# The shifted copies for a causal convolution, issued by SyncE instead of ScalarE

## What was changed

SyncE waits for the gated tile, issues its four copies, waits for them to land and issues the next chunk. ScalarE issues none of them.

```diff
-        def shifted_copies(eng, m, shifts):
+        def shifted_copies(eng, m):
             eng.wait_ge(u_done, m + 1)
             if m >= STACK_RING:
                 eng.wait_ge(pe_conv, m - STACK_RING + 1)
-            for s in shifts:
+            for s in range(SHIFTS):
                 eng.dma_start(STACK[m % STACK_RING][s * QUARTER:(s + 1) * QUARTER],
                               U[m % U_RING][:, s:s + STK]).then_inc(stack_landed[m % STACK_RING], 16)
...
             for m in range(KT):
+                shifted_copies(sp, m)
                 sp.wait_ge(*stacked(m))
                 for _ in range(BEHIND_STACK[m]):
                     chunk(c)
...
             for m in range(KT):
                 gate(m)
-                shifted_copies(act, m, range(SHIFTS))
                 if m == LN_FIRST + LAG:
```

## What the kernel has to compute

```python
def conformer_conv(x, norm_g, w_in, b_in, dw, dw_b, ln_g, ln_b, w_out, b_out):
    h = rms_norm(x, norm_g)
    u = h @ w_in + b_in                        # 1024 -> 2048
    a, gate = jnp.split(u, 2, axis=-1)
    u = a * jax.nn.sigmoid(gate)
    u = lax.conv_general_dilated(              # depthwise, causal, 31 taps
        u, dw[:, None, :], window_strides=(1,), padding=[(CONV_WIDTH - 1, 0)], ...) + dw_b
    u = jax.nn.silu(layer_norm(u, ln_g, ln_b))
    return u @ w_out + b_out

for i in range(2):
    x = x + (conformer_conv if i == 0 else swa_sink_attention)(x, ...)
    x = x + jnp.square(jax.nn.relu(rms_norm(x, g) @ w_up)) @ w_down
```

## Baseline

| what | value |
|---|---|
| median of 3 runs | 363.63 us |
| profiled execution | 362.43 us, span 360.6 us on the slowest core |
| spans of the cores | 358.8 to 360.6 us, granted clock 0.998 to 1.000 |
| TensorE matmuls busy | 341.6 us (95%) |
| VectorE, ScalarE, GpSimd busy | 165.9, 131.1, 81.3 us |
| queue 1 (SyncE) | 90.85 MB, 76.5% of the 16 DMA engines' span |
| queue 10 (ScalarE) | 4.81 MB, 5.9% |

### Profiler output for the unedited kernel

One profiled execution on the slowest core, in us unless ns is written; L12 is line 12 of the kernel. 1 busy time (PEld: TensorE's weight loads), 2 busy tenths in 40 slices (PEclk: granted clock), 3 DMA queues, 4 the chain that ended last, 5 costly groups with the idle time before them and its releaser, 6 DMA issues.

```text
span 360.6 us, 5889 instructions; the slowest of 8 cores (358.8 to 360.6 us)
## 1 busy us (share of the span) xinstructions
PE 341.6 (95%) x2428; PEld 279.8 (78%) x2428; DVE 165.9 (46%) x274; ACT 131.1 (36%) x222; POOL 81.3 (23%) x91
## 2 busy tenths in 40 slices
PE   0999999999999999999999999999998889999995
PEld 0998888887998999999999999999963633333331
DVE  1452211123565899889797656575227700101000
ACT  2221000015654666665665464634123611311000
POOL 0045333336200487434446000000020000000000
PEclk9999999999999999999999999999999999999999
DMA  7945888515997799999998658584999999999991
GB/s 152 336 140 139 164 274 269 184 57 159 300 337 284 260 319 328 323 352 337 274 367 262 237 215 254 200 259 183 321 333 343 332 343 334 336 335 343 334 300 35
DMA packets 20091, 96.06 MB, mean 266 GB/s; under 512 B 2352, under 2 KB 8416, under 8 KB 9312
## 3 DMA queue, kind: packets, MB, share of 16 engines
q1 hardware_dynamic: 13936, 90.85, 76.5%
q10 hardware_dynamic: 6096, 4.81, 5.9%
q0 software_dynamic: 32, 0.02, 0.0%
HBM read 91.78 MB, written 0.29 MB: 255 GB/s over the span
## 4 chain that ended last, share of the span: by engine, by line
PE 82%; DVE 7%; DMA 4%; ACT 3%; ACTq 2%; issue 1%; POOL 0%; SPq 0%; DVEq 0%
PE bank L419 27%; PE bank L430 18%; PE bank L397 15%; PE bank L421 12%; PE bank L442 5%; DMA stack<-glu 2%; DMA w_raw_in_hi<-in_w_all 2%; ACTq L336 2%; DVE w_lo L845 1%; ACT w_hi L672 1%; PE bank L592 1%; DVE glu L886 1%; PE bank L636 1%; DVE probs L1028 1%; PE bank L610 1%
## 5 line engine op out<-in xcount | busy, mean ns | idle before, releaser
L845 DVE TENSOR_TENSOR w_lo<-w_raw,w_hi 128x1024 fp32r<-128x1024 f32 x64 | 80.8, 1289 | 23.6 <-ACT w_hi L672 23.6
L419 PE MATMUL bank<-operand,w_hi 128*128 128x384 f32 x256 | 73.9, 363 | 0.7 <-DVE operand L930 0.7
L419 PE MATMUL bank<-hidden,w_hi 128*128 128x384 f32 x256 | 73.5, 360 | 0.0
L672 ACT ACTIVATE w_hi<-w_raw 128x2048 fp32r<-128x2048 f32 x32 | 61.1, 1911 | 17.4 <-PE bank L421 17.3
L421 PE MATMUL bank<-hidden,w_lo 128*128 128x192 f32 x256 | 64.3, 251 | 0.0
L421 PE MATMUL bank<-operand,w_lo 128*128 128x192 f32 x256 | 63.9, 250 | 0.0
L421 PEld LDWEIGHTS bank<-hidden,w_lo 128*128 128x128 f32 x256 | 49.0, 191 | 0.0
L421 PEld LDWEIGHTS bank<-operand,w_lo 128*128 128x128 f32 x256 | 48.8, 191 | 0.0
L419 PEld LDWEIGHTS bank<-operand,w_hi 128*128 128x128 f32 x256 | 48.0, 187 | 1.0 <-DVE operand L930 1.0
L419 PEld LDWEIGHTS bank<-hidden,w_hi 128*128 128x128 f32 x256 | 48.1, 188 | 0.0
L1120 POOL TENSOR_TENSOR hidden<-relu_squared,hidden 128x192 fp32r<-128x192 f32 x32 | 32.9, 1038 | 60.1 <-ACT hidden L727 60.1
(11 more groups left out here) (181 smaller groups left out, 370.5 us busy)
## 6 DMA issues: line engine op xcount, KB each, us to landing
w_raw<-in_w_all SPq DMA_DIRECT2D x65, 1024.0 KB, 11.8
w_raw_in_lo<-in_w_all SPq DMA_DIRECT2D x9, 1024.0 KB, 16.1
w_raw_in_hi<-in_w_all SPq DMA_DIRECT2D x8, 1024.0 KB, 14.1
stack<-glu ACTq DMA_DIRECT2D x32, 110.0 KB, 3.5
w_raw_in_residual<-in_w_all SPq DMA_DIRECT2D x2, 1024.0 KB, 22.8
w_raw_in_hi<-in_w_all SPq DMA_DIRECT2D x4, 256.0 KB, 7.4
residual<-in_x_t SPq DMA_DIRECT2D x4, 222.0 KB, 7.5
squares<-bias_scratch ACTq DMA_DIRECT2D x2, 384.0 KB, 12.0
```

The costliest lines, as they stand in the source:

```text
L419: pe.matmul(bank[:, 0:2 * W], wh[:, kk, js], operand.rearrange("p h t -> p (h t)"), start=start, stop=False)
L672: act.activation(hi_of(c)[:], raw(c)[:], ACT.Copy).then_inc(w_hi_done, 1)
L845: ins = dve.tensor_tensor(out=lo_of(c)[:, cols], in0=raw(c)[:, cols], in1=hi_of(c)[:, cols].bitcast(F32), op=ALU.subtract)
```

## Timing with the edit

The kernel now needs 2.6% more time.

The changed kernel takes 372.13 us (median of 10 runs, 370.77 to 384.45), the kernel before in the same sessions 363.34 us. The ratio is 1.0256, with a 95% interval from 1.023 to 1.0282: slower by 2.6%, outside the range that was forecast.

What follows compares the result with a forecast made beforehand. The prediction took TensorE to bound the stage. It counted 0.6 us gained at stack 1 and about 1 us lost at the first two or three taps, and forecast 364.2 us, between 362.4 and 369.0 us.

Steps and rivals of the forecast that it cites:

- TensorE bounds the stage, and the best gain is 0.6 us: Stage of the change: TensorE alternates taps and products, 9.03 us a round; only its 0.6 us wait for stack 1 can go.
- A turn is about 7.5 us: SyncE, per stack: chunk 0.33, issues 2.5, landing 3.5 us, 6.3 in all; 9.5 behind a whole chunk, mostly overlapped, so 7.5.
- Under 9.03 us a turn, the stacks stay ahead of their taps: SyncE against TensorE: a turn of about 7.5 us is under TensorE's 9.03 us round, so stacks land before their taps.
- About 1 us lost at the first two or three taps: TensorE's first two or three taps in the stage: the new order, with copies behind a chunk, costs about 1 us.
- Five or six turns of 10.1 us add 6 us: 369.8 us: Strongest way to slower: stacks behind chunks take 7.30 us, turns exceed TensorE's round by 1.1 us; slower by over 2%: 0.13.

## Afterwards

### Why the prediction was wrong

It forecast 364.2 us, with 84% on a time within 2% of the kernel before; the changed kernel took 372.13 us, 2.56% above it.

**The cause, as measured.** A stack is the four shifted copies of one gated tile; TensorE's taps, the matmuls of the convolution, need it whole. On SyncE the copies of a tile may start only when the previous tile's copies have landed and a 1 MB chunk of weights has been issued ahead of them. This turn took 9.5 us on the slowest core, the products and taps of a tile 8.95. The copies of tile 6 were issued at 77.1 us and not at 68.0, and TensorE stood idle for 6.3 us before their taps. Issuing the copies of the next tile ahead of the wait, on the same engine and queue, brought the kernel back to 0.9987 of the time before. Keeping the wait but issuing the chunk after the copies gave 1.0000. Dropping the wait, which also lets each chunk go well ahead of the next copies, gave 0.999. Keeping the order and giving the copies back to ScalarE's queue gave 1.0259, the whole loss. The order is the cause, and the queue and the issuing engine are not.

**TensorE bounds the stage, and the best gain is 0.6 us.** As an upper bound this held. The three kernels on SyncE without the turn took 0.9987, 1.0000 and 0.999 of the time before.

**A turn is about 7.5 us.** This is the step that failed first: it took 9.5 us. The sum had 0.33 us for the chunk, 2.5 us for four issues and 3.5 us to landing, 6.3 us in all, to which a chunk of 3.2 us would add up to 9.5; and it took most of the wait for the chunk to be hidden behind the issuing. Copies with a chunk just ahead landed in 6.0 to 7.2 us (medians of stacks 1 to 6), those of stacks 0 and 7 without one in 3.1. From the changed kernel, the copies of stack 5 (67.8 us) and of stack 7 (85.8 us):

```profile
L336 SPq DMA_DIRECT2D stack<-glu x4: 552/594/637, 67.8 to 69.7; - x4
DMA to landing us min/median/max: 6.5/6.6/7.0
...
L336 SPq DMA_DIRECT2D stack<-glu x4: 547/588/588, 85.8 to 87.7; - x4
DMA to landing us min/median/max: 2.9/3.1/3.2
```

The chunk adds 3.5 us to the landing of every copy of stack 5, the last one included, although that one is issued 2.3 us after the chunk; little of it hides behind the issuing. The 3.5 us came from a median over all copies of the kernel before. Its two stacks with a chunk issued within about a microsecond of them landed in 8.3 and 9.7 us (medians of the copies issued from 29 and from 41 us). One of them stood in the rows that the prediction used, as the 7.3 us before the taps of stack 1. It was put in as the rare case, and for six of the eight stacks the change makes something near it the rule.

**Under 9.03 us a turn, the stacks stay ahead of their taps.** This failed too, by itself. The test compared the turn with one steady round (9.03 us, from a first tap at 2.8 us; 8.95 us in the rounds after it), but the last taps do not come at the steady pace: there is no tile 8, so the taps of stack 6 follow 2.7 us after those of stack 5. In the kernel before, the taps of stack 1 start at 40.1 us and those of stack 6 at 79.0. By an estimate from these two times five turns have to fit into 38.9 us, so that a turn may last 7.8 us if stack 1 lands just when it is due, as it did on the slowest core. The 7.5 us of the prediction would still have passed. In the changed kernel stack 1 landed at 39.4 us and stack 6 at 85.8, 46.4 us later and so 7.5 us too late, and TensorE waited 7.3 us for stacks 2 and 6. Core 0 shows the wrong test alone. Its turns took 8.45 us, from chunk issues at 27.92 to 70.16 us, well under the round, and it still waited:

```profile
74.25 2.74 PE bank L443 x64
76.99 2.64 issue
79.62 4.49 PE bank L443 x64
```

Its span is 363.1 us, against 358.8 before. In the kernel before, the copies of stack 6 were issued at 68.0 us, with their landing 3 to 4 us after the last of them, some 5 us ahead of their taps at 79.0. In the changed kernel on core 5 the issue came 9 us later and the landing, at 85.8 us, almost 12.

**About 1 us lost at the first two or three taps.** This was near: TensorE waited 0.41 us for stack 1 and 1.01 us for stack 2. (With the gain of 0.6 us these terms give 364.0 us, and 364.2 was forecast; the difference is without weight.)

**Five or six turns of 10.1 us add 6 us: 369.8 us.** This was the strongest way to slower that was named, and it is the one that came, at 13% for slower by over 2% and outside the range. Its size was off in a telling way. The loss was not 1.1 us a turn: up to the taps of stack 5 the changed kernel was only 0.5 us behind. The slack was used up unseen until the one place where the need comes early, and there the idle time had a surcharge of 1.4 us: at a lower granted clock the taps took 4.12 us and not 2.74.

### What to carry to other kernels

When a DMA moves to a queue program that waits, add up the turn of that program (wait, other issues, own issues, landing), and take the landing from copies that met the same traffic as they will meet, not from the median. Compare the result with each deadline, the last ones of a loop in particular, where the steady interleaving of the consumer ends and slack is used up at once. If a move is wanted for other reasons, issue the copy ahead of the wait and the bulk transfer after it: same engine, same queue, and here 0.9987 instead of 1.0256.

### What the runs showed of the hardware

- The queue of a small copy did not matter here, its neighbour did. With a 1 MB load issued 0.4 us ahead of six stacks in eight, 110 KB copies took 6.4 us to land from ScalarE's queue and 6.5 us from SyncE's (medians of all 32 copies of a run); with no load ahead, 3.1 us from either. The distance counts: with SyncE's wait for the landing left out, copies issued 5.5 us behind a load landed in 2.8 us. The Trainium skill, in "DMA: Bandwidth & Descriptors", section "Queues, rings and completion order", says that each DMA engine goes round the queues it has work for, packet by packet. These runs give no sign that this lets a small copy past a load that is under way.
- An idle stretch of TensorE had a second price. On core 5, in the 6.31 us of idle time (79.58 to 85.89 us), the granted clock fell to the lower of its two levels (1.2 and 2.4 GHz). It was still there when the taps began, which took 4.12 us and not 2.74, and rose while they ran:

```profile
79.00:81.00 2.00, 0.58 (x16) 1.00 1.00 356
82.00:85.00 3.00, 0.00 (x0) 0.50 0.71 112
86.00:88.00 2.00, 2.00 (x28) 0.50 0.32 109
89.00:90.00 1.00, 1.00 (x29) 1.00 0.48 83
```

  (stretch, length, TensorE busy, granted clock, DMA share, GB/s, for core 5 of the changed kernel.) On core 0 the clock stayed at 1.00 through the 2.64 us of idle time and fell to 0.50 only when the taps were running again (0.50 from 81 to 83 us; 4.49 us for the taps), while core 4, idle for 3.14 us, kept a clock of 1.00 and took 2.8 us. What decides between these cases is open.
- The turn differed by core: 8.4 to 8.6 us on cores 0, 2, 4 and 6, and 9.1 to 9.5 us on 1, 3, 5 and 7 in the profiled execution, as did the spans, 363.0 to 364.3 against 366.5 to 369.0 us. It does not go by the core's number: in another execution cores 0 and 1 had 368.9 and 365.4 us. Why was not tried.
